# Softplus attention's cumulative sums as fp32r products of constants with the high and low parts of the softplus

**Trace summary.** The page is one execution under the profiler, slowest core; times in us unless marked ns, Lnnn a source line. Parts: engine busy times, 40 slices in busy tenths (PEclk is TensorE's granted clock), DMA queues, the critical chain, the costliest instruction groups (busy, mean ns, idle before and its releaser), DMA issues.

```text
span 1218.8 us, 19847 instructions
## 1 busy us (share of the span) xinstructions
PE 1205.2 (99%) x6499; PEld 1032.1 (85%) x6499; DVE 889.2 (73%) x1682; ACT 727.3 (60%) x1408; POOL 197.9 (16%) x242
## 2 busy tenths in 40 slices
PE   9999999999999999999999999999999999999997
PEld 6888898888888888888888888888888888888886
DVE  5899987874457556887888888888788875555554
ACT  6877566646786555756656665665665555444442
POOL 1131121110230000132231232232222210000000
PEclk9999999999999999999999999999999999999999
DMA  9656435533535553655555545555554565555541
GB/s 362 265 187 223 173 131 186 187 139 138 173 138 181 200 194 117 207 186 196 192 185 195 184 172 206 174 192 184 200 183 181 193 241 192 188 206 177 203 173 69
DMA packets 34887, 227.79 MB, mean 187 GB/s; under 512 B 5506, under 2 KB 5906, under 8 KB 8210
## 3 DMA queue, kind: packets, MB, share of 16 engines
q1 hardware_dynamic: 33536, 224.48, 51.5%
q10 hardware_dynamic: 1296, 2.61, 0.6%
HBM read 224.91 MB, written 2.17 MB: 186 GB/s over the span
## 4 chain that ended last, share of the span: by engine, by line
PE 88%; DVE 7%; DMA 2%; ACT 1%; issue 1%; SPq 0%; POOL 0%; DVEq 0%; ACTq 0%; POOLq 0%
PE bank L1439 33%; PE bank L1443 17%; PE bank L1465 10%; PE bank L1467 10%; PE bank L1466 10%; DVE w_lo L939 3%; DMA arena<-in_x_tok 2%; DVE arena L960 1%; PE bank L1568 1%; PE bank L1718 1%; PE bank L1716 1%; PE bank L1717 1%; ACT w_hi L490 1%; DVE arena L944 0%; PE bank L1544 0%
## 5 line engine op out<-in xcount | busy, mean ns | idle before, releaser
L939 DVE TENSOR_TENSOR w_lo<-raw,w_hi 128x512 fp32r<-128x512 f32 x816 | 567.3, 718 | 229.7 <-ACT w_hi L490 227.2
L490 ACT ACTIVATE w_hi<-raw 128x512 fp32r<-128x512 f32 x816 | 502.2, 629 | 360.2 <-PE bank L1439 186.7
L1439 PE MATMUL bank<-xhl,w_hi 128*128 128x512 f32 x2028 | 649.6, 397 | 2.1 <-DVE w_lo L939 1.5
L1443 PEld LDWEIGHTS bank<-xhl,w_lo 128*128 128x128 f32 x2028 | 381.1, 188 | 88.0
L1443 PE MATMUL bank<-xhl,w_lo 128*128 128x256 f32 x2028 | 398.8, 278 | 0.0
L1439 PEld LDWEIGHTS bank<-xhl,w_hi 128*128 128x128 f32 x2028 | 312.7, 189 | 3.6 <-DVE w_lo L939 1.3
L1465 PE MATMUL bank<-w_hi,ffn_act 128*128 128x512 f32 x336 | 130.7, 389 | 0.0
L1466 PE MATMUL bank<-w_lo,ffn_act 128*128 128x512 f32 x336 | 130.7, 389 | 0.0
L1467 PE MATMUL bank<-w_hi,ffn_act 128*128 128x512 f32 x336 | 130.7, 389 | 0.0
L457 POOL TENSOR_TENSOR arena<-arena,token_scale 128x256 f32<-128x256 f32 x88 | 78.6, 907 | 299.4 <-DVE arena L944 191.4
L1355 DVE SCALAR_TENSOR_TENSOR arena<-arena,fcw 128x256 f32<-128x256 f32 x176 | 85.3, 485 | 25.1 <-DVE arena L1355 4.2
(11 more groups left out here) (254 smaller groups left out, 956.4 us busy)
## 6 DMA issues: line engine op xcount, KB each, us to landing
raw<-in_wts SPq DMA_DIRECT2D x203, 1024.0 KB, 4.8
xfeat<-in_x SPq DMA_DIRECT2D x4, 512.0 KB, 9.6
arena<-in_x_tok SPq DMA_DIRECT2D x1, 2048.0 KB, 19.8
xfeat<-in_x_tok SPq DMA_DIRECT2D x1, 2048.0 KB, 9.3
out_y<-xfeat SPq DMA_DIRECT2D x8, 256.0 KB, 2.0
arena<-gate_rows SPq DMA_DIRECT2D x1, 1024.0 KB, 4.8
arena<-base_rows SPq DMA_DIRECT2D x4, 256.0 KB
arena<-in_post_gains ACTq DMA_DIRECT2D x1, 1024.0 KB, 5.2
```

The source lines that it names most:

```text
L490: nc.scalar.activation(w_hi[:, i % RING, :], raw[:, slot, quarter * PIECE:(quarter + 1) * PIECE], ACT.Copy).then_inc(hi_ready, 1)
L939: V.tensor_tensor(w_lo[:, i % RING, :], raw[:, slot, quarter * PIECE:(quarter + 1) * PIECE], w_hi[:, i % RING, :].bitcast(f32), ALU.subtra ...
L1439: return M(ps[j][:, :], w_hi[:, r % RING, kk * P:(kk + 1) * P], xhl[:, k, :, :].rearrange("p a t -> p (a t)"), start=(k == 0), stop=(k == ...
L1443: return M(ps[j][:, 0:T], w_lo[:, r % RING, kk * P:(kk + 1) * P], xhl[:, CHUNK_K * q + kk, 0, :], start=False, stop=False, skip_group_chec ...
```

**Starting point.**

| what | value |
|---|---|
| time, median of 3 | 1220.29 us |
| profiled execution: its time, its span | 1220.51 us, 1218.8 us |
| granted TensorE clock, mean | 0.999 of full |
| busy over the span: TensorE, VectorE, ScalarE, GpSimd | 99%, 73%, 60%, 16% |
| busy of 10 us at 310 to 320 us: TensorE, VectorE, ScalarE, GpSimd | 10.00, 7.15, 7.82, 7.09 us |
| the same at 350 to 360 us | 10.00, 5.86, 9.93, 4.38 us |
| TensorE's waits from 375 to 395 us (L1465 for VectorE, L1195) | 0.6 us |
| one softplus sum on VectorE, L1177, 128x384 | 550 ns |
| one logarithm on ScalarE, L719, 128x384 | 513 ns |
| one weight piece: ScalarE's L490, VectorE's L939 | 629 ns, 718 ns |

**Computes.**

```python
def stick_breaking_attention(q, k, v):
    for blk in range(T // Q_BLOCK):                  # Q_BLOCK = 128
        z = jnp.einsum('bhqd,bhkd->bhqk', q[:, :, q0:kend], k[:, :, :kend]) * scale
        valid = s_idx < t_idx
        log_beta = jax.nn.log_sigmoid(z)
        log_1m = jnp.where(valid, jax.nn.log_sigmoid(-z), 0.0)
        later = lax.cumsum(log_1m, axis=3, reverse=True) - log_1m
        att = jnp.where(valid, jnp.exp(log_beta + later), 0.0)
        outs.append(jnp.einsum('bhqk,bhkd->bhqd', att, v[:, :, :kend]))
```

**Patch.** The masked softplus is copied to an fp32r high part by ScalarE (`sp_split`), and VectorE subtracts that from it for the low part (`sp_rest`), which takes the softplus's own place in memory. The constants are copied once to fp32r (`signs`). `sb_c` has four fp32r products in place of three f32 ones, the two with the triangle over all 384 columns. In `PLACE` the products of batch 0, and the products, the value products and the transposes of batch 1, stand one piece later.

```diff
-for _r, (_s, _c, _a, _o) in enumerate(((174, 10, 19, 24), (200, 9, 14, 19))):
+for _r, (_s, _c, _a, _o) in enumerate(((174, 11, 19, 24), (200, 10, 15, 20))):
...
+        sp_low = nc.alloc_sbuf_tensor_at("sp_low", [P, BH, 1024], f32r, offset=base + 4 * a0)
+        sp_high = nc.alloc_sbuf_tensor_at("sp_high", [P, BH, 384], f32r, offset=base + 4 * 24 * T)
+        signs = nc.alloc_sbuf_tensor_at("signs", [P, 2, P], f32r, offset=base + 4 * (24 * T + BH * 384))
...
+            def sp_split(h):
+                follow(PLACE["sp", h] + 5)
+                act_e.wait_ge(s("sp_mask"), h + 1)
+                nc.scalar.activation(sp_high[:, h % BH, :], SP[h % BH], ACT.Copy).then_inc(s("sp_hi"), 1)
...
                 for h in heads:
                     sb_ln(h)
+                if r == 0:
+                    act_e.wait_ge(s("tri_ready"), 1)
+                    nc.scalar.activation(signs[:, :, :], checker[:, 0:2, :], ACT.Copy).then_inc(s("signs_ready"), 1)
+                for h in heads:
+                    sp_split(h)
...
+            def sp_rest(h):
+                follow(PLACE["sp", h] + 5)
+                dve.wait_ge(s("sp_hi"), h + 1)
+                V.tensor_tensor(sp_low[:, h % BH, 0:384], SP[h % BH], sp_high[:, h % BH, :].bitcast(f32), ALU.subtract
+                                ).then_inc(s("sp_lo"), 1)
...
                 for h in heads:
                     sb_softplus(h)
+                    if h % BH >= 2:
+                        sp_rest(h - 2)
+                for h in heads[2:]:
+                    sp_rest(h)
...
-                zb, sp_ = ZB[h % BH], SP[h % BH]
-                pe.wait_ge(s("sp_mask"), h + 1)
-                M(zb[:, 0:T], tri, sp_[:, 0:T], start=False, stop=False, skip_group_check=True)
-                M(zb[:, P:T], neg1, sp_[:, T:T + P], start=False, stop=False, skip_group_check=True)
-                M(zb[:, T:T + P], tri, sp_[:, T:T + P], start=False, stop=True, skip_group_check=True
+                zb, hi, lo = ZB[h % BH], sp_high[:, h % BH, :], sp_low[:, h % BH, 0:384]
+                pe.wait_ge(s("signs_ready"), 1)
+                pe.wait_ge(s("sp_lo"), h + 1)
+                M(zb[:, 0:384], signs[:, 0, :], hi, start=False, stop=False, skip_group_check=True)
+                M(zb[:, 0:384], signs[:, 0, :], lo, start=False, stop=False, skip_group_check=True)
+                M(zb[:, P:T], signs[:, 1, :], hi[:, T:T + P], start=False, stop=False, skip_group_check=True)
+                M(zb[:, P:T], signs[:, 1, :], lo[:, T:T + P], start=False, stop=True, skip_group_check=True
                   ).then_inc(s("c_mm"), 1)
```

More of the change, by code:

```diff
@@ L1691, in _ @@
                     sb_z(h)
-                pe.wait_ge(s("tri_ready"), 1)
                 for h in heads:
```

**Estimate beforehand.** TensorE, busy 99% of the span, was taken to bound the changed stretch. The terms -2.6 + 2.4 + 1.2 + 0.5 = +1.5 us gave 1221.8 us, in a range of 1217.6 to 1225.0 us.

**Effect.** The edit hardly moved the run time (+0.32%).

The changed kernel takes 1223.91 us (median of 6 runs, 1223.75 to 1225.95), the kernel before 1220.30 us (median of 6): slower, ratio 1.0032 with a 95% interval of 1.0022 to 1.0043. The profiled executions are a little closer than the medians: 1223.75 us beside 1220.51 us, with spans of 1222.0 and 1218.8 us, so the trace has 3.2 us to explain.

What follows compares the result with a forecast made beforehand.

Steps and rivals of the forecast that it cites:

- the outcome that had a chance of 0.37: Whole kernel: it ends slower, beside 0.47 for within 0.2% and 0.16 for faster.
- Sign and mechanism: Whole kernel: +1.5 us, as TensorE's cheaper products are outweighed by waits on a longer in-order chain over GpSimd, ScalarE and VectorE.
- the waits for low parts: TensorE at the heads' products: waits of 2.4 us in the second batch and 1.2 us in the first, forecast at 3.6 us.
- the output projection: Start of the output projection: everything behind, one piece later, arrives with less room, adding 0.5 us to a 0.6 us wait.
- the saving: TensorE's cumulative sums: fp32r products save 0.28 to 0.39 us a head, about 2.6 us over eight heads.
- The long wait: Second batch, after its first head: the token eviction stands between the first two copies, so TensorE waits about 2.4 us.
- Batch 0: First batch's products: alternating masks, copies and subtractions make TensorE wait an estimated 1.2 us.
- with no new wait: Whole kernel, case where TensorE waits nowhere new: 1217.5 us.
- a microsecond more in each batch with a whole piece of 1.36 us for the tail: Slower case: both batches' waits a microsecond longer and the later tail costing a whole piece, 1224.5 us.
- The rival: Follow-up's rival: the 16 added operations take ScalarE's and VectorE's time from weight pieces and gates, 1222 to 1224 us; no chance given.

**Why the prediction was right, and what it undersized.**

The prediction was 1221.8 us in a range of 1217.6 to 1225.0, with no change likelier than slower; the kernel took 1223.91 us, 3.6 us more than before. That is inside the range, but 2.1 us above the forecast and just past the 0.2% within which no change was forecast (ratio 1.0032, 1.0022 to 1.0043): the outcome that had a chance of 0.37 came. Sign and mechanism held. The size of the waits did not. Of the 2.1 us the trace gives 1.6: 1.1 from the waits for low parts, 0.3 from the output projection, 0.2 from the saving; most of the rest is that the medians lie 3.6 us apart and the profiled executions 3.2.

The main cause of the slowdown: TensorE, which bounds this stretch, now waits 4.7 us for low parts of the softplus that are made by ScalarE and VectorE in order, and the largest wait, 2.77 us, stands behind ScalarE's token eviction between the first and the second copy of batch 1. With the eviction moved behind the copies, and nothing else in the program changed, the kernel took 1221.31 us in place of 1223.91. The move also takes a GpSimd multiplication that the eviction releases away from VectorE's subtractions; the rows put about 1.0 us of the gain to that, an estimate that no run of its own separates.

- The saving, forecast 2.6 us: in the changed kernel's trace two heads take 1.09 us in place of 1.68, 2.4 us over eight heads. Right. Run without high and low parts, on constants, the products gained only 1.0 us (ratio 0.9991, 0.9982 to 1.0001): three copies of constants, two of them made for that run alone, put batch 0's masks off by 0.76 us, and before the change those masks were just in time.
- The long wait, forecast at about 2.4 us with the second copy ended near 360.5 us and the subtraction near 361.0: the copy ended at 360.39, the subtraction, which took 0.93 us and not about 0.5, at 361.36, and TensorE lost 2.77 us. The order of the work was right; the time for the subtraction was too short. It ran beside GpSimd's multiplication on the evicted tokens, which the forecast did not have; in every profile where the two overlap it took 0.92 to 0.95 us, and 0.54 to 0.64 us elsewhere.
- Undersized: the forecast gave the second pair of batch 1 no wait, and it lost another 0.6 us. The third and fourth copies ended in time, at 361.33 and 362.26 us, but VectorE came to their subtractions only at 362.98 and 364.05, behind a weight piece's subtraction that took 1.78 us in place of its mean of 0.72, beside the same multiplication. With the eviction moved, these waits were gone. Batch 0 lost 1.35 us where 1.2 was forecast. The waits for low parts, forecast at 3.6 us, were 4.7 us.
- Undersized: the later places of batch 1's value products and transposes were given 0.5 us at the output projection. The wait there grew by 0.79 us; with those places put back it was the old 0.6 us by the records, and the kernel took 1223.54 us.
- Not foreseen: the granted clock. In the profiles of two other kernels with the same long wait it falls to half around the wait's end; in the changed kernel's own profile it does not. The changed kernel's runs at a mean clock of 0.998 took 1223.75 to 1223.96 us, and two at 0.997 and 0.996 took 1224.87 and 1225.95; their median is little moved by it.
- Two sums in the forecast are a little off: with no new wait, 1220.29 less 2.6 is 1217.7 us and not 1217.5, and a microsecond more in each batch with a whole piece of 1.36 us for the tail gives 1224.7 and not 1224.5. Nothing hangs on either.

The rival, that the added work on ScalarE and VectorE itself costs the time, fell: with all 16 copies and subtractions done but the f32 products reading the masked softplus, the kernel took 1220.76 us beside 1220.39 (ratio 1.0002, 0.9992 to 1.0012). With the eviction and batch 0's products both moved later, it took 1219.88 us beside 1220.48 (ratio 0.9995, 0.9986 to 1.0005): without most of its waits the change is about even, not slower.

**What to carry to other kernels.**

When a product is made cheaper by splitting its operand, price the split as a chain of in-order engines, and write down what each engine does between two links of it: here a table load and two evictions, 2.6 us, stood between two copies of 0.5 us. Look also at what the operation in between releases: here the eviction set off a GpSimd multiplication, and VectorE's subtractions beside it took 0.93 and 1.78 us in place of 0.55 and 0.72. An engine that is busy 60% of the whole execution, as ScalarE is here, can still be the one that is waited for: from 350 to 360 us it was busy 8.75 of 10 us, and the next useful operation was queued behind another. A cheaper matmul also arrives earlier at its operands, so look at how just in time they came before counting its saving.

**What the runs showed of the hardware.**

The clock of TensorE fell to half (0.50, 1.2 GHz) around the end of a wait of 2.6 us, in the middle of a stretch at full clock (2.4 GHz): with batch 0's products moved later, from about 361.6 us, 1.3 us after the wait had ended, until about 365 us; with batch 1's later steps put back, from about 361.5 us, 0.5 us before its end, through 368 us; 128x512 matmuls then started every 0.43 us in place of 0.23. The same wait in the changed kernel's own profile was followed by full clock, while two of that kernel's six runs have a lower mean clock (0.997 and 0.996) and took 1 to 2 us longer. In the profiles whose longest wait for a low part was 0.8 or 0.9 us (both kernels with the eviction moved) the clock stayed full from 356 to 392 us, and their ten runs each lie within 0.55 us, while those of the kernels with the 2.6 us wait lie 1.6 to 2.8 us apart. What decides in a given run whether it falls was not tried.

Small fp32r matmuls are not all as cheap as their columns say. One head of four products took 0.545 us on average, where columns at the rate of the 512-column products (0.23 us each) would give 0.45. In the changed kernel:

```profile
318.38 0.22 PE L1679 MATMUL bank<-sp_high,signs 128*128 128x128 f32 x1
318.44 0.27 PE L1680 MATMUL bank<-sp_low,signs 128*128 128x128 f32 x1
318.55 0.39 PE L1677 MATMUL bank<-sp_high,signs 128*128 128x384 f32 x1
318.78 0.33 PE L1678 MATMUL bank<-sp_low,signs 128*128 128x384 f32 x1
```

From start to start the first product of 128 columns takes 0.06 us, its share by columns; the second takes 0.11, and the product of 384 columns behind it 0.23 in place of 0.17. The excess lies where one head ends and the next begins; its reason is open. In f32 the three products of a head, 512 columns in all, took 0.84 us, 3.7 times one fp32r product of 512 columns.

VectorE's subtractions take longer beside a GpSimd multiplication of 128x512: with the weight piece's L952 it is 1.77 to 1.78 us in the four profiles where it lies as it does in the changed kernel, beside a mean of 0.72 us, and 1.11 us in the kernel before, where the overlap is shorter (0.56 us). GpSimd's masks (selections of 128x128) go with far less: beside them the low part's subtraction took 0.54 to 0.64 us and a weight piece's 0.68 to 0.87 us.
